# Encoder block with experts on eight cores: one expert's weight rewriting less, and the rewriting beside the merge moved beside the projection

**Profile.** One profiled execution on the slowest core, in us unless ns is written; L12 is line 12 of the kernel. 1 busy time (PEld: TensorE's weight loads), 2 busy tenths in 40 slices (PEclk: granted clock), 3 DMA queues, 4 the chain that ended last, 5 costly groups with the idle time before them and its releaser, 6 DMA issues.

```text
span 2206.0 us, 42302 instructions; the slowest of 8 cores (2176.1 to 2206.0 us)
## 1 busy us (share of the span) xinstructions
PE 1976.9 (90%) x14169; PEld 1085.9 (49%) x14169; DVE 986.6 (45%) x1679; ACT 1001.9 (45%) x1742; POOL 616.4 (28%) x706
## 2 busy tenths in 40 slices
PE   6999999999999978777768879559999999999997
PEld 5964444476444545443445546434444444444443
DVE  4558995530000466777745556563232223222210
ACT  5567778843333566876334334312232222322222
POOL 4446662111110101121434433203222131323221
PEclk9999999999999797888989889769999999999999
DMA  9969889997998886899899897656779989899994
GB/s 227 241 106 134 130 127 141 140 148 144 173 158 143 169 206 155 116 174 144 133 218 222 206 227 190 193 103 186 199 189 194 277 140 233 203 210 197 229 175 71
DMA packets 168225, 384.48 MB, mean 174 GB/s; under 512 B 14928, under 2 KB 58064, under 8 KB 157520
## 3 DMA queue, kind: packets, MB, share of 16 engines
q0 software_dynamic: 85856, 170.66, 53.0%
q1 hardware_dynamic: 69776, 198.53, 32.3%
q10 hardware_dynamic: 12384, 12.58, 2.2%
HBM read 401.36 MB, written 163.58 MB: 256 GB/s over the span
## 4 chain that ended last, share of the span: by engine, by line
PE 72%; DVE 8%; DMA 7%; issue 6%; ACT 4%; POOL 2%; DVEq 0%; ACTq 0%; POOLq 0%; SPq 0%
PE ps_psA L494 18%; PE ps_psG L1829 10%; PE ps_psG L1835 10%; PE ps_psG L1849 10%; DMA sb_sg<-sgT 6%; PE ps_psA L490 6%; PE ps_psX L1434 3%; PE ps_yd L903 2%; PE ps_sps L872 2%; POOL sb_t L705 1%; PE ps_psE L1451 1%; DVE sb_stg L679 1%; PE ps_tpG L1797 1%; PE ps_yb L1112 1%; PE ps_msps L587 1%
## 5 line engine op out<-in xcount | busy, mean ns | idle before, releaser
L494 PE MATMUL ps_psA<-sb_hT,sb_wbf 128*128 128x512 bf16 x2304 | 523.3, 379 | 0.0
L494 PEld LDWEIGHTS ps_psA<-sb_hT,sb_wbf 128*128 128x128 bf16 x2304 | 225.0, 98 | 260.6
L1922 DVE TENSOR_TENSOR sb_actT<-sb_sa,ps_psG 128x512 bf16<-128x512 f32 x128 | 88.0, 688 | 467.5 <-PE ps_psG L1835 464.7
L1829 PE MATMUL ps_psG<-sb_xinT,sb_wgu 128*128 128x512 bf16 x1024 | 243.5, 381 | 1.1 <-DVE sb_xinT L1898 1.1
L1835 PE MATMUL ps_psG<-sb_xinT,sb_wgu 128*128 128x512 bf16 x1024 | 242.3, 379 | 0.0
L1849 PE MATMUL ps_psG<-sb_wdn,sb_actT 128*128 128x512 bf16 x1024 | 223.8, 379 | 1.2 <-DVE sb_actT L1922 1.2
L1875 ACT ACTIVATE sb_sa<-ps_psG 128x512 f32<-128x512 f32 x128 | 76.4, 597 | 317.2 <-PE ps_psG L1829 317.2
L1763 POOL DMA_INDIRECT out<-sb_yst,sb_idx_all x64 | 101.4, 1585 | 286.1 <-ACT sb_yst L1887 229.6
L1327 POOL TENSOR_TENSOR sb_mT<-sb_m,sb_m 128x256 bf16<-128x256 f32 x128 | 116.7, 917 | 158.4 <-DVE sb_m L1382 157.9
L1835 PEld LDWEIGHTS ps_psG<-sb_xinT,sb_wgu 128*128 128x128 bf16 x1024 | 100.5, 98 | 121.3 <-issue 1.1
L1829 PEld LDWEIGHTS ps_psG<-sb_xinT,sb_wgu 128*128 128x128 bf16 x1024 | 99.4, 98 | 119.5 <-issue 3.0
(11 more groups left out here) (164 smaller groups left out, 3054.0 us busy)
## 6 DMA issues: line engine op xcount, KB each, us to landing
sb_wgu<-wcv SPq DMA_DIRECT2D x40, 1024.0 KB, 13.9
sb_xt<-x SPq DMA_DIRECT2D x64, 512.0 KB, 8.7
wcv<-w_gate POOLq DMA_DIRECT2D x80, 256.0 KB, 10.9
wcv<-w_up POOLq DMA_DIRECT2D x80, 256.0 KB, 11.5
qkT<-sb_stg SPq DMA_DIRECT2D x80, 256.0 KB, 8.8
wcv<-w_down POOLq DMA_DIRECT2D x80, 256.0 KB, 8.4
sb_wdn<-wcv SPq DMA_DIRECT2D x20, 1024.0 KB, 15.8
sgT<-sb_stg SPq DMA_DIRECT2D x64, 256.0 KB, 10.4
```

The costliest lines, as they stand in the source:

```text
L494: ins = e.matmul(ps[:], lhsT=wb_[:, c, j * 128:(j + 1) * 128], rhs=hT[:, c, tb * 512:(tb + 1) * 512], start=(c == 0), stop=(c == 7))
L1829: ins = e.matmul(pa[:], lhsT=wgu[2 * k_][:, c, fsl], rhs=xT[:, c, :], start=(c == 0), stop=(c == 7))
```

**Old kernel.**

| what | us |
|---|---|
| median of 3 runs | 2211.07 |
| the 3 runs | 2205.15, 2211.07, 2245.54 |
| the profiled execution, its own time | 2207.66 |
| its span, slowest core (core 0) | 2206.0 |
| spans of the 8 cores | 2176.1 to 2206.0 |
| TensorE busy in the span | 1976.9 (90%) |
| VectorE, ScalarE, GpSimd busy | 986.6, 1001.9, 616.4 |

**Task.**

```python
h = rms_norm(x, norm1_g)
proj = h @ w_in                                   # 5888 columns: qA kA vA | qN kN vN | gA gN
y_a = dilated_attention(...) @ w_dil_branch       # three head groups, (window, dilation) (128,1) (512,4) (2048,16)
y_b = neighbourhood_attention(...) @ w_na_branch  # on a grid 64 wide
merged = sigmoid(ga) * y_a + sigmoid(gn) * y_b
x = x + merged @ w_out
h2 = rms_norm(x, norm2_g)
aff = softmax(h2 @ w_router)                      # 16 experts; each takes its 512 best tokens
for e in range(16):                               # xin: the 512 rows of h2 that e took
    x[idx[e]] += gate[e] * ((silu(xin @ w_gate[e]) * (xin @ w_up[e])) @ w_down[e])
```

**Change tried.** Three edits. PRE loses one expert, so nine are rewritten (experts 1, 2, 4, 5, 7, 8, 10, 12, 14) and seven are loaded raw (0, 3, 6, 9, 11, 13, 15; before, 0, 5, 8, 11, 13, 15). The threshold of the pace in the projection goes from 5.3 to 4.6. The conversions of the merge are taken out. The numbers come out as 12 + 139 + 23 + 42 = 216 = 24 x 9 conversions, all before the merge; before, 12 + 121 + 23 + 42 = 198 and 42 more in the merge.

```diff
-PRE = [1, 2, 3, 4, 6, 7, 9, 10, 12, 14]
+PRE = [1, 2, 4, 5, 7, 8, 10, 12, 14]
...
                     due += PACE[kd]
-                    if due >= 5.3:
-                        due -= 5.3
+                    if due >= 4.6:
+                        due -= 4.6
                         e.wait_ge(b_mm, n + 1)
                         convert_next(e, 1)
...
                     e.tensor_tensor(out=mT[tb % 2][:, ob, hf * 256:(hf + 1) * 256], in0=m1[q % 2][:], in1=m2[q % 2][:],
                                     op=ALU.add).then_inc(e_mT, 1)
-                    if q % 3 == 0:
-                        convert_next(e, 1)
```

**Forecast.** TensorE was taken to idle in the merge on late gate loads beside conversions. Core 5's 2195.3 less 33.1 and 4 gives 2158.2; plus 1 (projection), 0 (experts) and 1.66 around the span, 2160.9, kept as 2161 us; range 2148 to 2188.

**Outcome.** Faster: a run takes 2.6% less time than it did.

The changed kernel takes 2149.19 us (median of 4 runs, 2148.5 to 2294.08) against 2208.23 us (4 runs, 2205.15 to 2245.54). The ratio is 0.9736, with a 95% interval of 0.9712 to 0.9760: 2.6% faster. The run of 2294.08 us is an execution in which the granted clock of one die fell; such runs, and the one of 2245.54, are no part of a ratio, and where such an execution was the profiled one (the second kernel of experiment 8), its trace isn't read. The profiled execution has its own time of 2149.51 us and a span of 2147.9 us, 58.1 us less than the 2206.0 of before. A second measurement of the same kernel on another chip gave 0.9750 (0.9721 to 0.9780).

A forecast was written before the change was run, and what follows sets the result against it.

The forecast's parts named there:

- Merge: Merge: without 42 conversions, gate loads land in 18 to 27 us and the stalls go, about 48 us on core 0.
- The clock after a stall: Merge: the clock no longer falls after stalls, 1.3 us per stall, 4 us for three (0 to 6).
- Which core ends last: Whole kernel: core 5, with only 33.1 us of stalls, becomes slowest at 2158.2 us, so the gain is 47.8, not 52.
- Projection: Projection: 18 more conversions, 40 to 52 us of engine time, stay hidden; 1 us taken, weight loads late first.
- Rival B: Projection pays: at 98 to 100% the backlog reaches weight loads or stores, 13 us, time 2174; chance 0.14.
- Experts: Experts: 3, 6 and 9 loaded raw in place of 5 and 8 cost 0 us (0 to 10).
- Rival C: Experts become bound by transfers, raw loads delaying the gathers: 102 us against 47, time 2263; chance 0.03.
- A: Merge: gate loads stay late in part as q1 takes the freed engines, 36 us a load, time 2180; chance 0.17.
- D: Merge: the change does nothing, gates being late for another reason (sgT's 1 KB rows), time 2208; chance 0.04.

The follow-up runs named there:

- experiment 8: Changed kernel with eight experts rewritten (0.9769 of the kernel before); second kernel, eight with 14 conversions moved to the merge (0.9775); third, five rewritten (1.0067).
- experiment 1: Changed kernel plus 42 conversions in the merge, written in one piece each into a spare tensor nobody reads: 2179.07 and 2179.25 us, 0.991 of the kernel before.
- experiment 2: Changed kernel plus 42 spare conversions in the merge, the spare tensor laid out as the real one: 2195.95 us, 0.9959 of the kernel before.
- experiment 3: The kernel before, run again without any edit for a second trace: 2201.29 us.
- experiment 4: Changed kernel with the projection's threshold kept at 5.3, leaving 18 conversions in the merge's first blocks: 2166.24 us, 0.9836 of the kernel before.
- experiment 7: Changed kernel with 5 staging buffers in the projection in place of 7: 2155.65 us, 0.9772 of the kernel before.
- experiment 6: Ten experts rewritten as in the kernel before, but none of it in the merge and 163 conversions in the projection: 2188.39 us, 0.9944.
- experiment 5: Changed kernel with conversions moved from projection to merge: 14 gave 0.9747 of the kernel before, 28 gave 0.9877 (2176.05 us); changed kernel again as reference, 0.9750.

**Why the prediction was right, and where it was off.**

The forecast was 2161 us and 0.977, the measured 2149.19 and 0.9736; the range of 2148 to 2188 held it, close to its lower end. The sign and the main mechanism were as forecast; the gain was 58 us where the sum said 47.

1. *Merge.* Right in cause: no q0 beside the gates, no stall, as experiments 1 to 4 confirm from both sides. The landing was forecast at 18 to 27 us; the shortest is 9, and the medians of the cores are 13 to 17. My packet times for q1, 3.6 us per MB, were measured while conversions shared the engines; afterwards q1 moved 4.06 MB in 39.1% of 31 us, 3.0 us per MB, and the gates 2.10 MB in 20.9%, 6.5 us in place of 8.5. The time a packet takes was longer beside the conversions, and I had carried it over to a stretch without them. The other term was the share of the engines. The queues on core 4 while the first gate load was under way (1090 to 1100 us), and while the second was (1120.9 to 1135):

```profile
q10 hardware_dynamic: 2064, 2.10, 64.6%
q1 hardware_dynamic: 137, 0.54, 15.5%
```

```profile
q1 hardware_dynamic: 774, 2.26, 47.0%
q10 hardware_dynamic: 2064, 2.10, 44.5%
```

The 18 us worked out from the Trainium skill's taking turns (DMA: Bandwidth & Descriptors, Queues, rings and completion order) took q1 as never empty and 8.5 us for the load. Beside the first load q1 was nearly idle, and the load landed in 9.3 us. Beside the second both queues had work and about equal shares, and it landed in 13.7 us: 6.5 us over a share of 44.5 / 91.5 gives 13.4, so there the trace agrees with the rule.

2. *The clock after a stall* is the term that failed: 4 us forecast (0 to 6), 12 measured on core 5, whose forecast was the sum. The merge and choice of tokens on core 5, before and after, each with the same number of matmuls (columns as in the earlier trace rows):

```profile
1071.60:1347.20 275.60, 235.41 (x1853) 154.38 (x1854) 164.84 (x351) 100.41 (x215) 133.47 (x168) 0.92 0.93 218
1347.20:1465.80 118.60, 66.19 (x422) 46.35 (x420) 62.62 (x151) 37.20 (x82) 22.10 (x21) 0.67 0.64 164
```

```profile
1059.60:1292.10 232.50, 225.67 (x1853) 150.62 (x1853) 164.27 (x351) 100.04 (x214) 113.37 (x125) 0.99 0.67 216
1292.10:1406.90 114.80, 63.80 (x422) 44.19 (x420) 61.24 (x151) 36.96 (x82) 22.16 (x21) 0.72 0.66 166
```

1853 matmuls were busy for 235.4 us at a mean clock of 0.92, and for 225.7 at 0.99; 422 more 66.2 and 63.8. That is 9.7 + 2.4 = 12.1 us. Core 5 paid the most: on cores 0, 1, 3, 6 and 7 TensorE was busy 6.5 to 8.5 us less in the merge than before. I had read the price from one stall of core 0, whose low clock ended soon after 2.5 us. That was the cheapest of its three. The windows behind core 0's next stall, which ended at 1222.21:

```profile
1222.00:1224.00 2.00, 1.79 (x9) 1.33 (x10) 0.83 (x4) 0.00 (x0) 1.41 (x2) 0.50 0.54 186
1224.00:1226.00 2.00, 2.00 (x10) 1.23 (x9) 2.00 (x4) 0.02 (x1) 1.21 (x1) 0.50 0.40 144
```

The clock was still at 0.50 almost 4 us on. On core 5 the first stall ended at 1135.07, and

```profile
1135.00:1139.00 4.00, 3.93 (x17) 2.51 (x18) 2.83 (x7) 0.22 (x1) 3.23 (x4) 0.50 0.93 239
1139.00:1143.00 4.00, 4.00 (x16) 1.70 (x15) 1.05 (x3) 0.83 (x1) 1.00 (x2) 0.76 0.92 214
```

the clock was at 0.50 in the next 4 us and at 0.76 over the 4 after them. With 12.1 in place of 4, core 5's forecast becomes 2150.1 us in span: 8 of the 11 us by which the sum fell short.

3. *Which core ends last.* Right in kind: the spans lie within 17 us of each other (2131.0 to 2147.9) where they had been within 30, and the last is one that enters the merge last (1069.5). That it was core 4 and not core 5 is chance: core 5 entered 12 us earlier this time. Had it entered as late as before, it would have ended at 2135.5 + 12.0 = 2147.5 us, 2.6 us from the 2150.1 above.

4. *Projection.* 1 us taken; in the profiled execution the first attention product came between 1.3 us earlier (core 5) and 8.5 us later (core 4, the slowest), 1.0 on core 0. The first attention products of core 4, before and after, and its waits in the projection after:

```profile
L872 PE MATMUL ps_sps<-sb_qD,sb_kD x384: 243/398/559, 736.7 to 897.4; 64*128 64x256 bf16 x108, 64*128 64x192 bf16 x84
```

```profile
L872 PE MATMUL ps_sps<-sb_qD,sb_kD x384: 239/394/555, 745.2 to 900.0; 64*128 64x256 bf16 x108, 64*128 64x192 bf16 x84
```

```profile
DVE sb_stg L665 <- DMA qkT<-sb_stg: 8.2, 2, 6.3
...
PE ps_psA L494 <- DVE sb_stg L665: 4.1, 1, 4.1
...
ACT sb_stg L608 <- DMA sgT<-sb_stg: 3.2, 2, 2.7
```

The mean over the cores is 737.0 before and 740.8 after, but 736.2 and 736.4 in the pair on the other chip: the price is 0 to 4 us in the mean. The direction of the working held: the engines are full. Queues and landings in 130 to 440 us on core 4, after:

```profile
q0 software_dynamic: 16212, 23.38, 69.0%
q1 hardware_dynamic: 10224, 18.62, 42.4%
...
qkT<-sb_stg SPq DMA_DIRECT2D x71, 256.0 KB, 13.3
...
sb_wbf<-w_in POOLq DMA_DIRECT2D x4, 1024.0 KB, 25.5
```

The two shares add up to 111% (84% on this core before), so packets of the two queues overlap and "100%" was no ceiling; the stores' landing went from 6.8 to 13.3 us. On core 0, from which the working was made, they went from 90.8 to 95.1% and from 8.2 to 9.4 us, where I had worked out 98 to 100%. What I named as late first was wrong: not the weight loads (25.5 us of 69) but the staging stores, for which VectorE and ScalarE wait in the rows above. Experiment 7 makes this cover smaller and pays for it; experiment 6 uses up the others too. Rival B (13 us) happened in part on three cores, 8.5, 8.3 and 6.5 us, and on the rest by 3.1 us or less.

5. *Experts.* Right: 0 us forecast, 0 measured, with 6, 7 and 8 raw. Rival C was priced for the gathers; experiment 8 shows that the stage does become bound by transfers with eleven raw experts, but at the scatters.

6. *Rivals A and D* are refuted: A by the landings (medians of 13 to 17 us), D by experiments 1, 4 and 5.

**What to carry to other kernels.**

Background copies are free only up to what the one transfer with a deadline can bear beside them: work out its time from issue to need, then put the copies where TensorE is the bound and the transfers have slack in buffers. Fourteen copies beside the merge cost nothing, 28 cost about 1.3% of the time (some 28 us) and 42 some 55 us: a deadline gives a threshold, so a smaller and well spread dose may be as good as none. And where the slowest core counts, forecast every core, and read the price of a clock fall on several stalls, since it differs by a factor of two.

**What was not expected of the hardware.**

A DMA queue's packet time is no constant of the transfer: the same gate loads held the engines for 8.5 us per 2.10 MB beside conversions and 6.5 us without them. The low clock behind a stall of 10 to 18 us lasted little over 2.5 us in one case and over 5 us in another. And 42 conversions into a spare tensor gave merges of 265 us in the mean when written in one piece and 271 in the real layout, against 280 for the real ones; what makes these differences was not found.
